# Mixture-of-experts weight buffers that hold one row group of both experts of a pair, taken and released one by one

## The edit

A buffer now holds, for both experts, half of the contraction rows that it held of one. In HBM each partition's part is two contiguous pieces of 8 KB, one per expert, where it was one of 16 KB. TensorE waits for a buffer when it comes to its first row, and counts it back after the eight matmul calls that use it, where the order of the step allows that. The fourth gate-up step and the second down step of a pair go by output halves, as before, and give both buffers back at their end. The down step of the very last pair goes by contraction rows instead. The counts that SyncE, ScalarE and VectorE wait for are adapted.

```diff
-        gu_rows = a["w_gate_up"].rearrange("l e (p c k) n -> p (l e) c (k n)", p=P, k=2)
-        dn_rows = a["w_down"].rearrange("l e (c p k) n -> p (l e) c (k n)", p=P, k=4)
+        gu_rows = a["w_gate_up"].rearrange("l e (p c) n -> p (l e) c n", p=P)
+        dn_rows = a["w_down"].rearrange("l e (c p j k) n -> p (l e) c j (k n)", p=P, j=2, k=2)
...
             def load(p, c, dst, signal):
-                rows, k = (gu_rows, c // 2) if c < 8 else (dn_rows, c // 2 - 4)
-                sp.dma_start(dst.unsqueeze(1), rows[:, bass.ds(2 * p + c % 2, 1), k, :]).then_inc(signal, 16)
+                both = bass.ds(2 * p, 2)
+                rows = gu_rows[:, both, c, :] if c < 8 else dn_rows[:, both, (c - 8) // 2, c % 2, :]
+                sp.dma_start(dst.rearrange("p (e n) -> p e n", e=2), rows).then_inc(signal, 16)
...
                     if i >= NSLOT:
-                        sp.wait_ge(chunk_free, rounds * 60 + i - NSLOT + 2 - i % 2)
+                        sp.wait_ge(chunk_free, rounds * 120 + 2 * (i - NSLOT + 1))
                         load(p, c, slot[i % NSLOT], in_chunk[i % NSLOT])
...
                 for c in range(4):
-                    w = [chunk(2 * c + e).rearrange("p (k b n) -> p k b n", k=2, b=4) for e in range(2)]
+                    w = [None, None]
                     order = ([(kk, b) for b in (0, 2, 1, 3) for kk in range(2)] if c == 3 else
                              [(kk, b) for kk in range(2) for b in range(4)])
                     for j, (kk, b) in enumerate(order):
+                        if w[kk] is None:
+                            w[kk] = chunk(2 * c + kk).rearrange("p (e b n) -> p e b n", e=2, b=4)
                         for e in range(2):
                             m = mm(ps[SL * e:SL * e + SL, b, :], xg[:, 2 * c + kk, SL * e:SL * e + SL],
-                                   w[e][:, kk, b, :], start=(c == 0 and kk == 0),
+                                   w[kk][:, e, b, :], start=(c == 0 and kk == 0),
                                    stop=(c == 3 and kk == 1), skip_group_check=True)
                             if j == 7:
+                                m.then_inc(chunk_free, 2 if c == 3 else 1)
+                            elif j == 3 and c < 3:
                                 m.then_inc(chunk_free, 1)
...
-                    w = [chunk(8 + 2 * c + e).rearrange("p (k u n) -> p k u n", k=4, u=2) for e in range(2)]
-                    order = ([(kk, u) for u in range(2) for kk in range(4)] if c == 1 else
+                    w = [None, None]
+                    by_half = c == 1 and not last
+                    order = ([(kk, u) for u in range(2) for kk in range(4)] if by_half else
                              [(kk, u) for kk in range(4) for u in range(2)])
                     for j, (kk, u) in enumerate(order):
+                        if w[kk // 2] is None:
+                            w[kk // 2] = chunk(8 + 2 * c + kk // 2).rearrange("p (e k u n) -> p e k u n", e=2, k=2, u=2)
                         for e in range(2):
                             m = mm(ps[SL * e:SL * e + SL, u, :], hidT[:, 4 * c + kk, SL * e:SL * e + SL],
-                                   w[e][:, kk, u, :], start=(c == 0 and kk == 0), stop=(c == 1 and kk == 3),
+                                   w[kk // 2][:, e, kk % 2, u, :], start=(c == 0 and kk == 0), stop=(c == 1 and kk == 3),
                                    skip_group_check=True)
                             if j == 7:
+                                m.then_inc(chunk_free, 2 if by_half else 1)
+                            elif j == 3 and not by_half:
                                 m.then_inc(chunk_free, 1)
-                        if c == 1 and j == 3:
+                        if c == 1 and kk == 3 and u == 0:
                             m.then_inc(pe_down, 1)
```

More of the change, by code:

```diff
@@ L403, in _ @@
                 refill(10 + r, r, 2)
-            sp.wait_ge(chunk_free, 12 * (NP - 1) + 4)
+            sp.wait_ge(chunk_free, 24 * (NP - 1) + 6)
             sp.dma_start(final_g, a["final_norm_g"].rearrange("(a n) -> a n", a=1).to_broadcast([P, D])
@@ L409, in _ @@
             with sp.If(count > CAP):
-                sp.wait_ge(chunk_free, 12 * NP)
+                sp.wait_ge(chunk_free, 24 * NP)
                 with sp.Fori(0, PASSES - 1) as j:
@@ L414, in _ @@
                             s = EXTRA[c % 6]
-                            sp.wait_ge(chunk_free, (j * NP + p) * 12 + 12 * NP + c - 6 + 2 - c % 2)
+                            sp.wait_ge(chunk_free, (j * NP + p) * 24 + 24 * NP + 2 * (c - 5))
                             load(p, c, slot[s], in_chunk[s])
@@ L1238, in pair @@
                     else:
-                        act.wait_ge(chunk_free, n * 12 + 12)
+                        act.wait_ge(chunk_free, n * 24 + 24)
                     copy(ye[:, 512 * u:512 * u + 512], ps[:, u, :]).then_inc(ye_ready, 1)
@@ L1637, in pair @@
                     else:
-                        dve.wait_ge(chunk_free, n * 12 + 8)
+                        dve.wait_ge(chunk_free, n * 24 + 16)
                     dve.tensor_scalar(gate[:, at_u], ps[:, u, :], LIMIT, None, ALU.min).then_inc(gate_ready, 1)
```

## The computation

```python
def expert_block(args):
    xb, ei = args
    gu = xb @ w_gate_up[ei] + b_gate_up[ei]          # (128, 1024) @ (1024, 2048)
    gate = jnp.minimum(gu[:, :D_FF], SWIGLU_LIMIT)
    up = jnp.clip(gu[:, D_FF:], -SWIGLU_LIMIT, SWIGLU_LIMIT)
    act = gate * jax.nn.sigmoid(gate * SWIGLU_ALPHA)
    return ((up + 1.0) * act) @ w_down[ei] + b_down[ei]   # (128, 1024) @ (1024, 1024)
yp = lax.map(expert_block, (xp.reshape(n_blocks, MOE_BLOCK, D), blk_e)).reshape(cap, D)
y = jax.ops.segment_sum(yp[dest] * g_s[:, None].astype(yp.dtype), tok_s, num_segments=T)
```

## Baseline

| | us |
|---|---|
| median of three runs | 1256.46 (1256.01 to 1258.59) |
| profiled execution: its own time | 1256.33 |
| profiled execution: span | 1254.4 |
| TensorE matmul busy (share of the span) | 1157.9 (92%) |
| of it L965, w_gate_up | 464.9 |
| of it L1018, w_down | 227.7 |
| chain that ended last: PE, DMA | 56%, 38% |

### Its profile

How to read it: one execution, slowest core, us unless ns; L and a number is a source line. 1 busy time by engine, 2 the same in 40 slices (tenths; PEclk the granted TensorE clock), 3 DMA queues, 4 the chain that set the end, 5 groups by cost and what they waited for, 6 DMA issues and landing times.

```text
span 1254.4 us, 14478 instructions
## 1 busy us (share of the span) xinstructions
PE 1157.9 (92%) x5981; PEld 545.7 (43%) x5981; DVE 325.8 (26%) x573; ACT 162.3 (13%) x318; POOL 39.5 (3%) x62
## 2 busy tenths in 40 slices
PE   5999999999999999999889989898888989898996
PEld 3766767755443443434333433333343434243422
DVE  2244445643221321213031211212121212030213
ACT  2224422212110100101010000000000101010103
POOL 3061100000000000000000000000000000000000
PEclk9999999999999999999999999999999999999998
DMA  9356461368599999999999999999999999999993
GB/s 322 107 197 235 177 197 71 136 234 335 210 429 426 429 427 427 427 428 428 427 426 426 428 428 428 428 427 426 428 428 428 427 427 429 428 427 426 429 427 126
DMA packets 46824, 449.11 MB, mean 358 GB/s; under 512 B 4514, under 2 KB 14286, under 8 KB 21029
## 3 DMA queue, kind: packets, MB, share of 16 engines
q1 hardware_dynamic: 44645, 428.75, 82.2%
q0 software_dynamic: 1792, 18.88, 4.0%
q10 hardware_dynamic: 328, 0.60, 0.2%
HBM read 446.76 MB, written 1.68 MB: 357 GB/s over the span
## 4 chain that ended last, share of the span: by engine, by line
PE 56%; DMA 38%; ACT 2%; DVE 2%; issue 1%; SPq 1%; DVEq 0%; ACTq 0%
DMA arena<-in_w_gate_up 28%; PE ps L965 16%; PE ps L1018 11%; DMA arena<-in_w_down 10%; PE ps L802 5%; PE ps L919 4%; PE ps L641 2%; PE ps L785 2%; PE ps L522 1%; PE ps L659 1%; ACT arena L1064 1%; PE ps L568 1%; PE ps L682 1%; PE ps L1030 1%; PE ps L618 1%
## 5 line engine op out<-in xcount | busy, mean ns | idle before, releaser
L965 PE MATMUL ps<-arena 128*64 128x512 f32 x2048 | 464.9, 608 | 49.7 <-DMA arena<-in_w_gate_up 44.9
L965 PEld LDWEIGHTS ps<-arena 128*64 128x64 f32 x2048 | 158.8, 139 | 343.7 <-issue 337.7
L1018 PE MATMUL ps<-arena 128*64 128x512 f32 x1024 | 227.7, 598 | 10.2 <-DMA arena<-in_w_down 6.1
L1064 ACT ACTIVATE arena<-ps 128x512 f32<-128x512 f32 (+11 forms) x177 | 94.7, 555 | 403.3 <-PE ps L1018 217.8
L1018 PEld LDWEIGHTS ps<-arena 128*64 128x64 f32 x1024 | 77.3, 137 | 150.0 <-issue 143.7
L1639 DVE TENSOR_SCALAR arena<-ps 128x512 f32<-128x512 f32 x32 | 22.1, 692 | 455.8 <-PE ps L965 455.8
L1227 ACT ACTIVATE arena<-arena 128x512 f32<-128x512 f32 x32 | 20.2, 630 | 530.9 <-DVE arena L1639 530.9
L1671 DVE SCALAR_TENSOR_TENSOR arena<-arena 72x1024 f32<-72x1024 f32 x15 | 19.2, 1280 | 228.9 <-ACT arena L1064 228.9
L919 PEld LDWEIGHTS ps<-arena 128*128 128x128 f32 x512 | 58.4, 192 | 13.1 <-issue 12.2
L919 PE MATMUL ps<-arena 128*128 128x128 f32 x512 | 61.4, 278 | 0.1
L802 PE MATMUL ps<-arena 128*128 128x264 f32 x256 | 59.6, 387 | 0.0
(11 more groups left out here) (289 smaller groups left out, 689.8 us busy)
## 6 DMA issues: line engine op xcount, KB each, us to landing
arena<-in_w_gate_up SPq DMA_DIRECT2D x128, 2048.0 KB, 36.6
arena<-in_w_down SPq DMA_DIRECT2D x64, 2048.0 KB, 36.6
arena<-in_w_in SPq DMA_DIRECT2D x8, 1024.0 KB, 9.5
arena<-in_w_out SPq DMA_DIRECT2D x2, 2048.0 KB, 11.6
arena<-in_w_in SPq DMA_DIRECT2D x2, 1088.0 KB, 12.8
arena<-in_w_in SPq DMA_DIRECT2D x1, 2048.0 KB, 24.2
arena<-in_x_prompt SPq DMA_DIRECT2D x3, 512.0 KB
arena<-in_consts SPq DMA_DIRECT2D x1, 1046.5 KB, 8.1
```

The source lines that it names most:

```text
L965: m = mm(ps[SL * e:SL * e + SL, b, :], xg[:, 2 * c + kk, SL * e:SL * e + SL], w[e][:, kk, b, :], start=(c == 0 and kk == 0), stop=(c == 3 ...
L1018: m = mm(ps[SL * e:SL * e + SL, u, :], hidT[:, 4 * c + kk, SL * e:SL * e + SL], w[e][:, kk, u, :], start=(c == 0 and kk == 0), stop=(c == ...
L1064: return act.activation(out, in_, ACT.Copy)
```

## On the chip

Run time went up by 0.65%.

The changed kernel takes 1265.45 us (median of four runs, 1264.17 to 1266.9) against 1256.24 us before (median of four): 1.0065 times as long, 95% interval 1.0046 to 1.0084, some 8 to 9 us slower. The profiled executions have spans of 1264.3 and 1254.4 us.

What follows compares the result with a forecast made beforehand. The weight stream was taken to bound the stage from about 335 us to the end. Terms: 3.5 + 2.3 - 1.7 = 4.1 us less than 1256.5, so 1252.4 us, range 1248.5 to 1258.5.

Steps and rivals of the forecast that it cites:

- the price of the pieces: Weight stream: pieces of 8 KB instead of 16 KB cost 0.4%, at most 3.4 us; half taken, 1.7 us.
- a gain of 5.8 us: Weight stream restarting 3.5 us sooner, plus 2.3 us saved in the last two pairs.
- the case that the alternation between experts and the halved pieces cost 1% of the stream: Weight stream loses 9 us against 5.8 us gained: about 1259.6 us; chance of slower 0.14.
- the start: Stream restart after the first ten buffers: first buffer given back after 16 matmuls instead of 32, 3.5 us sooner.
- the end: Last two pairs: less work after the last buffer lands; 0.5 us plus 1.8 us from the pair before, 2.3 us.

## Looking back

### Why the prediction was wrong

**The main cause.** The kernel is slower because each partition's part of a buffer comes from HBM in two pieces of 8 KB where it was one of 16 KB. That costs each DMA engine 9 to 10 ns per further piece. The weight stream bounds the time, so its loss goes straight to the end: 427 or 428 GB/s became 421, and the stream from restart to last landing took 913.7 us in place of 900.7. With the 8 KB layout alone, one expert per buffer and everything else as before, the kernel took 1270.4 us against 1256.3. With two experts in turn but pieces of 16 KB it took 1257.3 us, no difference. With w_down alone cut into 4 KB, which makes the same number of pieces, it took 1271.5 us.

**The step that failed: the price of the pieces.** The prediction put 3.4 us on them at most and took half, 1.7 us. The measured price is 13.0 us, almost eight times the term. It had read the price from the stretch from 240 to 255 us of the kernel before, taken for loads in mainly 1 KB pieces, at 392 GB/s only some 6% below the stream. That stretch is something else. Its packets, and the rate and packets of a stretch that does consist of 1 KB pieces (w_in, 174 to 188 us, also before the change):

```profile
DMA packets 1491, 5.89 MB, mean 392 GB/s; under 512 B 192, under 2 KB 320, under 8 KB 1258
```

```profile
174.00:188.00 14.00, 13.93 (x69) 10.06 (x68) 9.89 (x30) 3.17 (x10) 0.00 (x0) 1.00 1.10 349
DMA packets 4819, 4.88 MB, mean 349 GB/s; under 512 B 64, under 2 KB 4818, under 8 KB 4818
```

From 240 to 255 us only 320 of 1491 packets are under 2 KB. The 233 of 8 KB or more are w_gate_up in pieces of 16 KB; they hold 3.8 of the 5.9 MB, and nearly all the rest is w_out in 2 KB pieces. So most of that stretch already ran at the stream's own piece size, and pieces looked cheap. Where the pieces are 1 KB, the rate is 349 GB/s, 18% below 427. Scaled as the prediction scaled its 6%, that is 1.1% for the step to 8 KB, some 10 us by estimate: against a gain of 5.8 us the sum would have come out slower, and even half of it would have eaten nearly all of the gain. Counted by pieces, an engine needs 46.9 ns for 1 KB at 349 GB/s / 16, against a sixteenth of the 612 ns that 16 KB take at 428: some 9 ns per piece, the price that the 8 KB and 4 KB layouts show. The mechanism, a cost per piece, was right; its size was misread. The prediction also named 1259.6 us for the case that the alternation between experts and the halved pieces cost 1% of the stream. The pieces alone cost 1.5%.

In the Trainium skill, the page "DMA: Bandwidth & Descriptors", section "Why small descriptors are slow (HBM only)", names a fixed overhead of some three cycles per packet and calls joining consecutive descriptors into a packet worth it only up to 256 B; here even the step from pieces of 16 to pieces of 8 KB costs 1.5% of the rate, so the measurement decides. In its section "Measured (HBM→SBUF, 128 partitions, SWDGE, issued from GpSimd)" the same page gives about 10.5 ns per packet, from the floor of a 4 KB transfer; the 9 to 10 ns per further piece of these traces, on SyncE's queue, agree with that in size.

**Right: the start.** The prediction had the first buffer given back half a step sooner, 3.5 us. Against the start of the first step the refill went out 3.4 us sooner (3.72 us after it in place of 7.15), and the queue did not run dry afterwards. Set against the kernel with the 8 KB layout alone, the changed one is 4.9 us faster (1265.45 against 1270.38 us, each to some 2.5 us by its interval). In the profiled executions it is 3.7 us (spans of 1264.3 and 1268.0), of which the earlier restart is 2.6 (330.07 against 332.68 us). This is what taking and releasing buffers one by one is worth, as far as reading two experts in turn is free at 8 KB as it was at 16.

**Wrong: the end.** The prediction gave 2.3 us to the last two pairs: TensorE was to run a quarter of the last down step of pair 14, the last but one, before that step's last buffer landed (1.8 us), and to drop a wait of 0.5 us in the last pair. About 0.3 us came of it: in the changed kernel the last pair's down matmuls end at 1250.67 us, 6.9 us after the bytes stop; before, 7.2 us after the last buffer lands. Before the change TensorE had waited only half a microsecond ahead of either step, and a step can't begin earlier than the work ahead of it ends. In the changed kernel its last wait for a buffer ends in pair 14's last gate-up step:

```profile
1163.72 7.60 PE L968 MATMUL ps<-arena 128*64 128x512 f32 x28 [3.88 <-DMA arena<-in_w_gate_up]
```

From there to the end of the last down matmuls TensorE works for 87 us with only short waits for VectorE and ScalarE, so its backlog sets the end and not the last buffer, and fewer matmuls left behind that buffer gain next to nothing. In that profiled execution the last down matmuls also took 15.4 us, where the same 64 took 13.95 us in a run of the changed kernel with the order of the very last step put back to output halves: the granted clock was 0.50 from 1235 to 1238 us, the lower level of 1.2 GHz, after four microseconds with 1.4 us of matmuls. Before the change the clock stayed at full after a like gap, and why it fell here was not tried. No loss shows from it at the end: from the restart to the last down matmul this execution took 920.6 us, and with a full clock the run with that order put back took 920.3 us, and one with fewer transfers queued 920.5 us.

**The sum, with measured terms:** stream +13.0 us, restart -2.8 us in the span, end -0.3 us: +9.9 us, the difference of the spans.

### What to carry to other kernels

In a stage that the DMA engines bound, count the contiguous pieces of a new buffer layout, not only its bytes: here each further piece cost an engine 9 to 10 ns, at 8 KB as at 4 KB, and 1.5% of a 900 us stream was more than an earlier start could bring back. Before a price is read from another stretch of the trace, count the packets there by size: the right stretch (1 KB pieces at 349 GB/s) gave the price, a mixed one hid it. A run that changes the layout alone settles it. A shorter step after the last transfer is worth only what the engine idles ahead of it.

### What the runs showed of the hardware

A fuller queue looks like a bottleneck and is none: with twice the pieces SyncE was held 4.4 to 4.6 us in each issue (0.33 to 0.38 us before) and took 27% of the chain, yet with issues of 0.37 us the rate stayed 421 GB/s. The DMA share was 1.01 at 428, 421 and 408 GB/s and 1.10 at 349 GB/s in 1 KB pieces, so a full share does not say that the engines move all they can. From 1 KB to 8 KB a further piece cost an engine the same 9 to 10 ns. Reading two experts in turn in pieces of 16 KB, 8 MB apart in w_gate_up and 4 MB in w_down, cost nothing that these runs can measure (1257.3 against 1256.3 us).
